# Joining the two directions of each head ahead of one fp32r value product

### What is the reference?

```python
dm = b[..., :, None] - b[..., None, :] + ic[..., None, :]
dm = jnp.where(mask, dm, -jnp.inf)
s = jnp.einsum('bhtd,bhsd->bhts', qc, kc) * jnp.exp(dm - m_t[..., None])
num = jnp.einsum('bhts,bhsd->bhtd', s, vc) + inter[..., None] * jnp.einsum('bhtd,bhde->bhte', qc, C)
den = jnp.sum(s, axis=-1) + inter * jnp.einsum('bhtd,bhd->bht', qc, n)
h = num / jnp.maximum(jnp.abs(den), jnp.exp(-m_t))[..., None]
...
return hc_f + flip(hc_b), hx_f + flip(hx_b)
```

### What was edited?

The weighted scores of all ten chunks of a head are kept in one buffer (`p_all`). When all are there, the denominators are computed, each direction's chunks are multiplied by the reciprocal of its denominator, and the two directions are added. The sum is split into a high and a low fp32r part, as are the values, and one product of three fp32r matmuls for each chunk and half gives the normalised sum of both directions in `ps[3]`. It stands behind the projections of the next head; the last head's stands behind the first halves of four blocks of the output projection. The mask is added to the gate rows once for each head (`g_mk`) instead of to every diagonal block. `o_sig` and `z_s` have two buffers, the scores' ring has four banks. The low part of weight tile 1 is made by VectorE. The gate columns, the loads and projections of `zb` and the second modulation are reordered. Of the removed code only the tables, the buffers and GpSimd's part are repeated in this cut; the rest of it is in the kernel above.

```diff
     FOLDED = [t[0] in ("wa", "wb") for t in TILES]
-    LOWS = [sum(not f for f in FOLDED[:b + 1]) for b in range(len(TILES))]
+    ON_DVE = [f or b == 1 for b, f in enumerate(FOLDED)]
+    LOWS = [sum(d == ON_DVE[b] for d in ON_DVE[:b + 1]) for b in range(len(TILES))]
...
-        PB = 4
-        p_buf = [r(f"p_buf{i}", [P, 2 * NW]) for i in range(PB)]
+        P_WIDTH = [2 * NW] * NCC + [NW + DIAG] * NCX
+        P_AT = [sum(P_WIDTH[:j]) for j in range(NCH)]
+        p_all = at("p_all", [P, sum(P_WIDTH)], F32, r.at)
+        p_low = r("p_low", [P, sum(P_WIDTH)], F32R)
+        PH = 5
+        p_high = [r(f"p_high{i}", [P, NW], F32R) for i in range(PH)]
         p_sum = r("p_sum", [P, 2, NW])
         g_bc = r("g_bc", [P, 2, NW])
+        g_mk = r("g_mk", [P, 2, NW])
         em_bc = r("em_bc", [P, 2, NW])
         LOW_ROW = 32
         q_t = r("q_t", [P, 2, NW])
         q_raw = [r(f"q_raw{i}", [P, NQ]) for i in range(2)]
         hh = r("hh", [P, 2, NW])
-        o_sig = r("o_sig", [P, 2, NW])
-        z_s = r("z_s", [P, 2, NW])
+        h2 = r("h2", [P, 2, NW])
+        v_high = r("v_high", [P, NCH, DH], F32R)
+        z_s = [r(f"z_s{i}", [P, 2, NW]) for i in range(2)]
+        v_low = [at(f"v_low{i}", [P, NCH, DH], F32R, base + size([P, 2, TA])) for i, base in enumerate((KVA, KVB))]
...
-            return ((a, NW, 0), (0, a + DIAG, NW - a))
+            return ((0, a, NW, a), (1, a, a + DIAG, NW)) + (((1, 0, a, 0),) if a else ())
...
+            def add(h, j):
+                RS.read(pool, ("s", h, j))
+                if h and j == 0:
+                    for d in range(2):
+                        RS.wait(pool, ("den", h - 1, d))
+                for d, a, b, at_ in ranges(j):
+                    part = p_of(j, at_, at_ + b - a)
+                    before = zero[:].to_broadcast([P, b - a]) if j == 0 else p_sum[:, d, a:b]
+                    pool.tensor_tensor(p_sum[:, d, a:b], part, before, ALU.add)
+                pool.drain().then_inc(p_added, 1)
+            def split(h, j):
+                n = h * NCH + j
+                pool.wait_ge(p_split, n + 1)
+                pool.tensor_tensor(p_of(j, 0, NW, p_low), p_of(j, 0, NW), p_high[n % PH][:].bitcast(F32), ALU.subtract
+                                   ).then_inc(p_ready, 1)
+            low_next_to(0, 5)
             for h in range(HEADS):
-                following = TI[("za", 2 * h + 1)]
                 for j in range(NCH):
-                    n = h * NCH + j
-                    RS.read(pool, ("s", h, j))
-                    for d, (a, b, at_) in enumerate(ranges(j)):
-                        part = p_buf[n % PB][:, at_:at_ + b - a]
-                        if j == 0:
-                            pool.tensor_tensor(p_sum[:, d, a:b], part, zero[:].to_broadcast([P, b - a]), ALU.add)
-                        else:
-                            pool.tensor_tensor(p_sum[:, d, a:b], p_sum[:, d, a:b], part, ALU.add)
-                    pool.drain().then_inc(p_added, 1)
-                    if j < RING:
-                        low_to(TILES[following + 1 + j])
-                if h + 1 < HEADS:
-                    low_to(("za", 2 * h + 3))
+                    add(h, j)
+                    if h == 0 and j in (2, 3):
+                        low_next_to(1, j - 2)
+                    if j == 4:
+                        low_next_to(h + 1, 2)
+                low_next_to(h + 1, 5)
+                if h == HEADS - 1:
+                    low_to(("wo", 0, 1))
+                for j in range(NCH):
+                    split(h, j)
+                    if j == 4:
+                        low_next_to(h + 2, 0)
+                low_next_to(h + 2, 1)
...
+            def project_head(h):
+                for d in range(2):
+                    head_job(("sel", h, 0, d))
+                head_job(("q", 2 * h))
+                if h:
+                    for d in range(2):
+                        head_job(("den", h - 1, d))
+                head_job(("q", 2 * h + 1))
+                for d in range(2):
+                    head_job(("sel", h, 1, d))
+                for n in ("o", "za"):
+                    for i in range(2):
+                        head_job((n, 2 * h + i))
+            def scores(h):
+                pe.wait_ge(q_silu, 2 * h + 2)
+                pe.wait_ge(k_silu, 2 * HEADS)
+                if h >= 2:
+                    pe.wait_ge(x_landed[4 + h], 48)
+                for j in range(NCH):
+                    if h and j == HS_AT:
+                        head_job(("hs", h - 1))
+                    dst = RS.take(pe, ("s", h, j))
+                    for i in range(2):
+                        ins = pe.matmul(dst[:, 0:NW], k_t[h][:, i, j * P:(j + 1) * P], q_t[:, i, :], start=(i == 0),
+                                        stop=(i == 1))
+                    ins.then_inc(RS.done, 1)
+            def values(h):
+                pe.wait_ge(v_done, h + 1)
+                if h:
+                    pe.wait_ge(hh_gated, h)
+                for j in range(NCH):
+                    n = h * NCH + j
+                    pe.wait_ge(p_ready, n + 1)
+                    for m in range(2):
+                        c = slice(m * P, (m + 1) * P)
+                        ins = three(ps[3][:, m, 0:NW], v_high[:, j, c], v_low[h % 2][:, j, c], p_high[n % PH][:],
+                                    p_of(j, 0, NW, p_low), j == 0, j == NCH - 1)
+                    ins.then_inc(pv_done, 1)
...
+            project_head(0)
             RA.all_read(pe)
+            scores(0)
+            for h in range(1, HEADS):
+                project_head(h)
+                values(h - 1)
+                scores(h)
+            def out_part(m, first, last):
+                dst = RE.slot(("wo", m))
+                s = weights(("wo", m, first // KB))
+                for n in range(first, last):
                     if m == 0:
+                        if n < KB:
                             pe.wait_ge(yf_low, n + 1)
                         else:
                             pe.wait_ge(y_low, n - KB + 1)
                     c = slice((n % KB) * P, (n % KB + 1) * P)
+                    ins = three(dst[:, 0:NW], w_hi[s][:, c], w_lo[s][:, c], y_part(y_hi, n), y_part(y_lo, n), n == 0, n == 2 * KB - 1)
+                if last == KB:
+                    ins.then_inc(wo_half, 1)
+                elif last == 2 * KB:
+                    ins.then_inc(RE.done, 1)
             RS.all_read(pe)
+            for m in range(4):
+                RE.take(pe, ("wo", m))
+                out_part(m, 0, KB)
+                if m == 0:
+                    for d in range(2):
+                        head_job(("den", HEADS - 1, d))
+            values(HEADS - 1)
+            EARLY_M = 3
+            for m in range(EARLY_M):
+                out_part(m, KB, 2 * KB - 2)
+                if m == 0:
+                    head_job(("hs", HEADS - 1))
+            for m in range(EARLY_M):
+                out_part(m, 2 * KB - 2, 2 * KB)
+            for m in range(EARLY_M, 4):
+                out_part(m, KB, 2 * KB)
+            RP.all_read(pe)
+            for m in range(4, KB):
+                RE.take(pe, ("wo", m))
+                out_part(m, 0, KB)
+                out_part(m, KB, 2 * KB)
...
             def exponentials(h, j):
...
+                if j == 0:
+                    act.wait_ge(gm_set, h + 1)
+                if h:
+                    act.wait_ge(pv_done, (h - 1) * NCH + j + 1)
+                for d, a, b, at_ in ranges(j):
+                    col = cols[:, 0, j, HEADS * d + h:HEADS * d + h + 1]
+                    pieces = [(g_bc, a, b, at_)]
+                    if j >= NCC and d == 0:
+                        pieces = [(g_mk, a, a + DIAG, at_)] + ([(g_bc, a + DIAG, b, at_ + DIAG)] if b > a + DIAG else [])
+                    elif j >= NCC and at_ == NW:
+                        pieces = [(g_mk, a, b, at_)]
+                    for src, lo, hi, to in pieces:
+                        ins = act.activation(p_of(j, to, to + hi - lo), src[:, d, lo:hi], ACT.Exp, scale=-1.0, bias=col)
+                ins.then_inc(e_exp, 1)
+            def split(h, j):
                 n = h * NCH + j
+                act.wait_ge(p_joined, n + 1)
+                if n >= PH:
+                    act.wait_ge(pv_done, n - PH + 1)
+                act.activation(p_high[n % PH][:], p_of(j, 0, NW), ACT.Copy).then_inc(p_split, 1)
+            def v_split_of(h):
+                if h >= 2:
+                    act.wait_ge(x_landed[4 + h], 48)
+                act.wait_ge(pv_done, NCH * h)
+                for i in range(2):
+                    c = slice(5 * i, 5 * i + 5)
+                    ins = act.activation(v_high[:, c, :], v_tok[h][:, c, :], ACT.Copy)
+                ins.then_inc(v_split, 1)
...
+            evict(0)
             for h in range(HEADS):
+                for j in range(NCH):
+                    if h and j < NCH - 5:
+                        split(h - 1, j + 5)
```

(196 more changed lines are left out.)

370 lines of the change are left out of this document (87 added, 283 removed).

### What did one profiled run look like?

How to read it: one execution, slowest core, us unless ns; L and a number is a source line. 1 busy time by engine, 2 the same in 40 slices (tenths; PEclk the granted TensorE clock), 3 DMA queues, 4 the chain that set the end, 5 groups by cost and what they waited for, 6 DMA issues and landing times.

```text
span 864.0 us, 12909 instructions; the slowest of 8 cores (851.3 to 864.0 us)
## 1 busy us (share of the span) xinstructions
PE 793.2 (92%) x4676; PEld 690.0 (80%) x4676; DVE 472.7 (55%) x611; ACT 302.7 (35%) x466; POOL 237.8 (28%) x162
## 2 busy tenths in 40 slices
PE   4869998999899997889999999999998989799996
PEld 2438997898798996889996786877876889699882
DVE  3875524893574655246446585575668543495002
ACT  4652311222541132433375175283483233210001
POOL 0033111311255222410246328228156245000000
PEclk9979999999999998999999999999999999999998
DMA  8992438247723547533331034151220435999930
GB/s 266 336 312 68 122 116 236 63 123 224 208 94 123 171 152 230 167 134 112 96 100 47 22 102 146 50 144 76 74 74 0 143 98 139 313 328 315 340 122 25
DMA packets 35162, 129.85 MB, mean 150 GB/s; under 512 B 3842, under 2 KB 5514, under 8 KB 33948
## 3 DMA queue, kind: packets, MB, share of 16 engines
q1 hardware_dynamic: 34524, 123.78, 46.0%
q10 hardware_dynamic: 576, 5.24, 1.9%
HBM read 116.95 MB, written 12.06 MB: 149 GB/s over the span
## 4 chain that ended last, share of the span: by engine, by line
PE 54%; DVE 18%; DMA 10%; ACT 5%; DVEq 5%; issue 5%; POOL 2%; ACTq 1%; POOLq 1%; SPq 0%
PE ps L773 8%; PE ps L775 8%; PE ps L774 8%; PE ps L1160 7%; PE ps L1075 6%; DMA ada<-in_ada_w 5%; PE ps L1082 3%; PE ps L1190 3%; DMA w_raw<-in_tiles 3%; PE ps L872 2%; DVE acc L1577 2%; DVE dn L1920 2%; PE ps L1173 2%; DVEq L1904 2%; DVE k_t L1671 1%
## 5 line engine op out<-in xcount | busy, mean ns | idle before, releaser
L462 POOL TENSOR_TENSOR w_lo<-w_raw,w_hi 128x1024 fp32r<-128x1024 f32 x66 | 169.0, 2568 | 426.3 <-ACT w_hi L1211 422.7
L1211 ACT ACTIVATE w_hi<-w_raw 128x1024 fp32r<-128x1024 f32 x74 | 76.4, 1054 | 66.5 <-DMA w_raw<-in_tiles 50.8
L773 PE MATMUL ps<-hw,w_hi 128*128 128x368 f32 (+1 forms) x256 | 89.9, 351 | 10.5 <-POOL w_lo L462 9.9
L773 PE MATMUL ps<-w_hi,h_hi 128*128 128x256 f32 (+1 forms) x320 | 91.6, 286 | 0.0
L775 PE MATMUL ps<-w_hi,h_lo 128*128 128x256 f32 (+1 forms) x320 | 91.1, 285 | 0.0
L774 PE MATMUL ps<-w_lo,h_hi 128*128 128x256 f32 (+1 forms) x320 | 91.0, 284 | 0.0
L774 PE MATMUL ps<-hw,w_hi 128*128 128x368 f32 (+1 forms) x256 | 86.9, 339 | 0.0
L775 PE MATMUL ps<-hw,w_lo 128*128 128x368 f32 (+1 forms) x256 | 86.7, 339 | 0.0
L1075 PE MATMUL ps<-p_buf,v_tok 128*128 128x368 f32 (+7 forms) x320 | 75.9, 383 | 9.4 <-DVEq L1968 9.3
L1075 PEld LDWEIGHTS ps<-p_buf,v_tok 128*128 128x128 f32 x320 | 54.6, 194 | 34.0 <-issue 15.6
L1577 DVE SCALAR_TENSOR_TENSOR acc<-ada,c_silu,acc 128x1024 f32<-128x1024 f32 x28 | 44.4, 1585 | 36.4 <-DMA ada<-in_ada_w 33.8
(11 more groups left out here) (254 smaller groups left out, 1585.9 us busy)
## 6 DMA issues: line engine op xcount, KB each, us to landing
w_raw<-in_tiles SPq DMA_DIRECT2D x74, 512.0 KB, 3.6
w_two<-in_tiles SPq DMA_DIRECT2D x28, 1024.0 KB, 11.1
ada<-in_ada_w SPq DMA_DIRECT2D x32, 512.0 KB, 4.2
ada_buf<-in_ada_w SPq DMA_DIRECT2D x16, 512.0 KB, 18.7
x_raw<-in_x_tok SPq DMA_DIRECT2D x8, 512.0 KB, 12.2
st_scratch<-st SPq DMA_DIRECT2D x16, 192.0 KB, 7.8
v_raw<-st_scratch SPq DMA_DIRECT2D x6, 512.0 KB, 6.4
xh_scratch<-xh_t SPq DMA_DIRECT2D x6, 512.0 KB, 4.3
```

Of the source, the lines that this page charges most:

```text
L462: return eng.tensor_tensor(w_lo[s][:], w_raw[s][:], w_hi[s][:].bitcast(F32), ALU.subtract)
L773: pe.matmul(dst, ah, bh, start=start, stop=False)
L1211: act.activation(w_hi[SLOT[n]][:], w_raw[SLOT[n]][:], ACT.Copy).then_inc(w_high, 1)
```

### How long did it take before?

| | before |
|---|---|
| median of 3 runs | 869.08 us (864.13 to 938.9) |
| profiled execution: time, span of the slowest core | 865.55 us, 864.0 us |
| PE, DVE, ACT, POOL busy | 92%, 55%, 35%, 28% |
| mean granted TensorE clock, by core | 0.971 to 0.98 |
| value products (L1075), busy | 75.9 us |
| scores (L1082), busy | 55.9 us |
| PE waiting at L1075 for the drain behind the weighting (L1968), 400 to 760 us | 9.3 us in 9 waits |
| chain of waits: PE, DVE, DMA, ACT | 54%, 18%, 10%, 5% |

### What happened to the run time?

Slower: a run takes 6.4% more time than it did.

The change made the kernel slower: 925.72 us (median of four runs, 920.62 to 950.74) against 870.27 us of the kernel before measured with it; the ratio is 1.064, with a 95% interval of 1.055 to 1.073. One run of each kernel (950.74 and 938.9 us) was in a slower state, with a lower granted clock on one die, and the ratio leaves these two out. The profiled execution took 925.71 us, its span on the slowest core (core 2) is 923.9 us; the granted clock of this core was 0.883 on average, of core 7 0.933.

The account below looks back on a forecast made before the run. TensorE was taken to set the time around the change, with the other engines keeping up. The terms -24 - 3 - 7 - 4 + 12 summed to -26 us, so 843 us, range 822 to 865.

Parts of the forecast that it names:

- both still fit in 53 us: In each head: VectorE, busy 38 of 59 us, and GpSimd, busy 27, would still keep up after the added work.
- the 13 us forecast for the new products and additions: VectorE in each head: multiplying and adding all chunks again, some 13 us at 0.4 us per operation.
- The wait for the sums: In each head TensorE waits 3 to 5 us because denominators need all GpSimd sums; takes back about 12 us.
- The saving of TensorE, 24 us: Value product of each head: about 16 us in fp32 becomes about 10.1 in fp32r, 6 us per head.
- The last head's reordering: Last head: part of the 9 us that value products wait for weighted scores goes, 7 us saved.
- the idle starts of the heads: TensorE's idle time at each head's start, about 1 us each, should go, 4 us saved.
- The start: Weight low parts moved to VectorE at the start give back part of 9.9 us waited for GpSimd, 3 us.
- The rival: Chain outgrows the projections hiding it; TensorE waits 10 us or more per head, about 880 us; slower outcomes given 0.08.

### Why was the prediction wrong?

The kernel was forecast 26 us faster, at 843 us, with 0.62 for faster by over 2%; it became 55 us slower, 925.7 against 870.3 us.

**The main cause (37 of 55 us): in the four heads and the output projection, VectorE's work came to stand in series with TensorE's, and GpSimd's operations made it longer.** Before, scores and value products alternated chunk by chunk, and the engines worked beside each other. After, a head's value product needs all of its weighting, the denominators, the products with their reciprocals and the additions, which VectorE does in one in-order row of about 41 us (557 to 598.5 us in the trace) while TensorE's projections cover about 25 (144 matmuls at 0.17 to 0.18 us); then VectorE waits for the value product (8.4 us), and the next head's weighting follows the next scores. That ring takes 66.1 us, where a head took 59.4; the third head took 64.3. The first head took 73.0 us: in it TensorE also waited 9.9 us for GpSimd's sums, behind which its projections stand. From the last head's first score to layer 1 the kernel took 128.6 us instead of 116.7. In the whole stretch TensorE was idle for 67.9 us instead of 18.5. It was tested by taking work out: without the products with the reciprocals the stretch was 305.6 us instead of 332.2, and every head 6 to 8 us shorter.

**The step that failed** was "In a head of 59 us VectorE was busy for 38 and GpSimd for 27, so both still fit in 53 us". It compares sums of busy time with a period. Its own sum was short, too: 38 us and the 13 us forecast for the new products and additions are 51, and the low part of the values, which got no price and took 2.8 us at best, makes it 54, over the 53; the work that the change removes was not taken off. VectorE's share did fit as measured: it was busy for 47.8 of the 66.1 us of the second head, and for 214.5 of 332 us in all. But the work was not free to lie anywhere in the period; it had to lie between the last weighting and the value product. The chain should have been added up instead: 5.5 us of normalisation, 3.2 of mask, 7.3 of denominators, 25 of joined chunks, values' low part and query, then the value product and the scores.

**The second failure in that step: the two engines were added up as if they did not meet.** GpSimd's work rose from 132 to 187 us in the stretch, and operations of VectorE with both inputs in SBUF stood still while GpSimd's ran: the low part of the values took 5.03 us beside a GpSimd operation and 2.82 without one. With the low parts of the weights of q, o and z_a cut to 32 columns VectorE did the same operations in 196.9 us instead of 214.5, and the heads took 307.8 us instead of 332.2. Most of that came off the first head (58.3 us instead of 73.0), where the sums were no longer late; how much is the sums and how much VectorE's standing still was not parted. The Trainium skill says in "SBUF — State Buffer", section "SBUF: two separate sides", that VectorE and GpSimd hold their shared pair of ports as an exclusive lock for a whole instruction, VectorE when it runs in a two-port mode or has two SBUF inputs against a GpSimd operation that reads SBUF. The trace agrees: the 5.03 us operation began 0.3 us behind such an operation of GpSimd and ended 2.7 us after it, nearly the 2.82 us that it takes alone.

**The wait for the sums** was forecast at 3 to 5 us for each head, about 12 us in all, and was the only new wait in the sum. It measured 11.8 us in all; that the total fits is luck, as 9.9 us of it lay in the first head. Missing from the sum were 31.9 us of waiting for the joined chunks, 10.4 us for the norm's root and 6.6 us for weights.

**The saving of TensorE, 24 us, was right in its unit price and too large in its effect.** Where the clock was full, the new matmuls stood 0.17 us apart, as forecast. But a head's value product, forecast at 10.1 us, took 17 to 22 us from its first start to its last end, as it waited for its chunks; with VectorE's products and the low parts of the q, o and z_a weights left out it still took 13.8. The Trainium skill's "FP8 and Floating Point Precision", section "TensorE Precision Notes", says that true fp32 takes four passes; the rows agree, 0.62 us against 0.17 for 368 columns, a factor of 3.7. But TensorE's busy time fell by only 12.6 us. Behind the new waits the clock was at its lower level: after 9.8 us without work the matmuls stood 0.31 us apart for 3 us, and the granted clock of the stretch was 0.90 instead of 0.99. With those parts left out and the gate columns back it was 0.97, and the busy time 21.7 us under that of the kernel before.

**The last head's reordering (forecast -7 us) and the idle starts of the heads (-4 us) brought nothing either.** The waits for weighted scores that the first was to remove had been 5.7 us in the last head, less than the 7. After the change TensorE was idle for 26.1 us from the last head's first score to layer 1 instead of 14.2, with 6.7 us of waiting for chunks, 6.6 us for low parts of weights and 5.6 us for the norm's root. In the three heads before it, its idle time grew from 1.4 us to between 11 and 18 us each.

**The start (forecast -3 us) cost 18 us.** The diff moved the gate columns in two queues. In TensorE's, their transposes came to stand behind one more key block and waited 13.7 us for its bank, which ScalarE empties only behind rows of the window that DMA brings late (it waited up to 5.3 us for one). In VectorE's, the emptying of their own banks came to stand behind sums that wait for DMA (7.3 and 2.7 us) and behind a convolution, which made TensorE wait another 7.5 us. With the columns back in both queues and nothing else changed, the first score came at 449.0 us instead of 469.4, and the kernel took 898.9 us, 1.042 of the kernel before where the whole change took 1.064. The forecast priced the one part of the reordering that had a wait in the rows of before, and took the rest for nothing. That part, the low part of weight tile 1 on VectorE, may have been worth its 3 us: with the columns back the first score came 2.5 us ahead of the kernel before. It was not tried by itself.

**The rival named it.** "The chain sums, denominators, reciprocals, products, splits becomes longer than the projections that hide it", at about 880 us: the heads' part alone (the kernel with the columns back) came to 898.9 us. All ways to be slower together had been given a chance of 0.08. The chunks' wait for their denominators, one link of it, was not what cost the time: with the chunks no longer waiting for the denominators, and the same work otherwise, the kernel took 923.1 us, 1.068 of the kernel before. It is the amount of in-order work and what GpSimd adds to it.

**What stays open.** With the columns back, the reciprocals' products and the low parts left out together, the kernel took 862.4 us, just the time of the kernel before (864.2). So even a shortened ring did not bring the 24 us. The first three heads were then about 2.6 us shorter each than before, and the last with the output projection 5.9 us longer (122.6 us instead of 116.7). TensorE still waited 10.4 us for the norm's root, which ScalarE computes behind all exponentials, and 11.0 us for chunks. These were seen in the trace and not tested. Nor was the placement of the last head's product behind half of the output projection tried by itself, so why the last head takes longer is not shown.

### What carries over to other kernels?

Before work is taken from the busiest engine and given to others, write down the ring that the new order makes (last input of a stage to first output of the next, engine by engine, in the order of each queue) and compare its length with the work that is to hide it; sums of busy time only say that it is not impossible. Count an operation of VectorE with two SBUF inputs as its own length plus the rest of the GpSimd operation that it meets (here 2.8 us became 5.0). And look at each moved line in the queue it moves in: an operation that empties a bank and is put behind one that waits for a DMA makes TensorE wait for that DMA, and a product that is put behind another in TensorE's queue may come to need the bank of that one.

### What did the runs show of the hardware?

- Which of VectorE's operations stand still beside GpSimd's is seen in their spread (ns, shortest, median, longest, slowest core after):

```profile
L2012 DVE TENSOR_TENSOR p_all<-p_all,dn x92: 193/301/2759, 523.5 to 746.5; 128x46 f32<-128x46 f32 x40, 128x322 f32<-128x322 f32 x8, 128x276 f32<-128x276 f32 x8, 128x92 f32<-128x92 f32 x8
...
L1985 DVE SCALAR_TENSOR_TENSOR p_all<-ps,p_all x64: 189/363/543, 484.4 to 705.1; 128x368 f32<-128x368 f32 x32, 128x46 f32<-128x46 f32 x32
```

  The products with both inputs in SBUF take 0.19 us at the shortest and up to 2.76 us; an addition of 46 columns, also within SBUF, took 0.21 us as a rule and once 2.25. The weightings of up to 368 columns, with one input in PSUM, never took more than 0.54, though GpSimd's sums run beside them.
- The lower clock adds to the cost of a long wait: 0.31 instead of 0.17 us per matmul for 3 us behind the 9.8 us wait, and a granted clock of 0.74 in the 50 us with the 21 us of waits, 1.00 in the same 50 us with the columns back.
- A reciprocal of 368 columns takes VectorE 2.45 us, where an addition or product of 368 columns takes about 0.54 undisturbed; three of them stand in the ring of each head.
